# Filler products for TensorE in the pauses of the token norms of a four-layer block

### What is the reference?

```python
def first_block(x, c, ...):
    for layer in range(2):
        shift, scale, gate = split(silu(c) @ w_ada[layer] + b_ada[layer], 3)
        h = rmsnorm(x, g_pre[layer]) * (1.0 + scale) + shift
        y = even_mixer(h, ...) if layer == 0 else odd_mixer(h, ...)
        x = x + gate * rmsnorm(y, g_post[layer])

def second_block(x, c, ...):
    for i in range(2):
        sh1, sc1, g1, sh2, sc2, g2 = split(silu(c) @ ada_w[i] + ada_b[i], 6)
        h = modulate(rms_norm(x, norm1_g[i]), sh1, sc1)
        y = conformer_conv(h, ...) if i == 0 else hgrn2_mixer(h, ...)   # the first has silu(layer_norm(.)) inside
        x = x + g1 * y
        h = modulate(rms_norm(x, norm2_g[i]), sh2, sc2)
        x = x + g2 * (relu(h @ w1[i]) ** 2 @ w2[i])
    return rms_norm(x, final_g)
```

### What was edited?

A norm can be given `busy=(bank, counts)`. `keep_busy` then has TensorE multiply the identity with a constant table of 512 columns, in plain fp32, into a bank that nothing reads: `counts[0]` products ahead of the wait for the added-up squares (or, in a norm that sums chunk by chunk, as many of 256 columns after each sum), `counts[1]` after the last sum and ahead of the wait for the reciprocal root, and `counts[2]` after the spread. Nine norms get it.

```diff
@@ -644,6 +644,11 @@
                         nc.vector.scalar_tensor_tensor(lo, self.t[:, j % 2, :], self.bias(j), hi.bitcast(F32), ALU.add, ALU.subtract).then_inc(self.split.sem, 1)
 
 
+        def keep_busy(pe, number, n, columns=S):
+
+            for _ in range(n):
+                nc.tensor.matmul(bank[number][:, 0:columns], ident, tab("cos64", n=columns), start=True, stop=True)
+
         stat_column = itertools.cycle((96, 104, 112, 120))
 
         class TokenNorm(Stage):
@@ -651,7 +656,9 @@
 
 
 
-            def __init__(self, src, n, gain, made, added=0, hi=None, lo=None, bias=None, out=None, add=None, func=None, centered=False, scratch_kb=16, banks=(4, 5), mod=None):
+            def __init__(self, src, n, gain, made, added=0, hi=None, lo=None, bias=None, out=None, add=None, func=None, centered=False, scratch_kb=16, banks=(4, 5), mod=None, busy=None):
+                self.busy = busy
+                self.busy_before = bank_read.get(busy[0]) if busy else None
                 self.src = src if callable(src) else lambda k: src[:, k, :]
                 self.n, self.gain, self.added, self.hi, self.lo, self.bias = n, gain, added, hi, lo, bias
                 self.out, self.addto, self.func, self.centered, self.mod = out, add, func, centered, mod
@@ -680,10 +687,14 @@
 
             def pe_step(self, pe, i):
                 n, m = self.n, self.added
+                busy, counts = self.busy or (None, (0, 0, 0))
                 if i == 0:
                     for mark in self.before:
                         free_bank(pe, mark)
+                if i == (n if self.centered else n - 1 if m else 0):
+                    free_bank(pe, self.busy_before)
                 if m and i == n - 1:
+                    keep_busy(pe, busy, counts[0])
                     pe.wait_ge(self.added_up.sem, self.added_up.at(m - 1))
                     self.sum_block(0, self.total, True).then_inc(self.summed.sem, 1)
                     for k in range(m, n):
@@ -695,12 +706,15 @@
                         self.sum_block(NT, self.src(i), i == 0)
                     pe.wait_ge(self.squared.sem, self.squared.at(i + 1))
                     self.sum_block(0, self.sq[:, i % 2, :], i == 0 and not self.centered).then_inc(self.summed.sem, 1)
+                    keep_busy(pe, busy, counts[0], S // 2)
                 elif i == n:
+                    keep_busy(pe, busy, counts[1])
                     pe.wait_ge(self.rooted.sem, self.rooted.at(6 if self.centered else 2))
                     for b, columns in zip(self.banks, (self.root, self.mean)):
                         for j in range(NT):
                             last = nc.tensor.matmul(bank[b][:, j * P:(j + 1) * P], columns[:, j:j + 1].to_broadcast([P, P]), ident, start=True, stop=True)
                     last.then_inc(self.spread.sem, 1)
+                    keep_busy(pe, busy, counts[2])
 
             def act_step(self, act, i):
                 n, m = self.n, self.added
@@ -1267,7 +1281,7 @@
             def add(eng, b, t, j, half, free):
                 nc.vector.tensor_tensor(Y(t), b[:], Y(t), ALU.add).then_inc(free.sem, 1)
             y2 = Project(8, 4, P, HH, HL, [], add, evac_engine="dve", chunks=mla_out.done)
-            post = TokenNorm(Y, C, lambda k: GAIN[:, 8 + k:9 + k], y2.free, added=6, out=lambda k: XT[:, k, :], add=lambda k: XT[:, k, :])
+            post = TokenNorm(Y, C, lambda k: GAIN[:, 8 + k:9 + k], y2.free, added=6, out=lambda k: XT[:, k, :], add=lambda k: XT[:, k, :], busy=(7, (2, 1, 3)))
             post_gain = gate_gain(0)
             pre, pre_gain = odd_norm(post.normed)
             weave((y2, 0, 1), (ModBias(16, 44), 1.1, 1), (post_gain, 1.2, 1), (pre_gain, 1.3, 1), (post, 1.2, 1, 0, C + 1),
@@ -1277,7 +1291,7 @@
         def odd_norm(made):
 
             gains = mod_gain(1)
-            return TokenNorm(XT, C, lambda k: GAIN[:, k:k + 1], made, hi=HH, lo=HL, bias=lambda k: MOD[:, 24 + k:25 + k], banks=(5,)), gains
+            return TokenNorm(XT, C, lambda k: GAIN[:, k:k + 1], made, hi=HH, lo=HL, bias=lambda k: MOD[:, 24 + k:25 + k], banks=(5,), busy=(7, (1, 1, 2))), gains
 
         class HeadNorm(Stage):
 
@@ -1432,9 +1446,9 @@
             oh = lambda k: HH[:, k, :] if k < 4 else FH[:, k - 4, :]
             ol = lambda k: HL[:, k, :] if k < 4 else FL[:, k - 4, :]
             yp = Project(8, C, P, oh, ol, [(hn.split, 4)], plain_evac(Y, 0), chunks=[None] * 4 + [after(fox_out.done, k) for k in range(4)], ada=ada_next(range(7)))
-            post = TokenNorm(Y, C, lambda k: GAIN[:, 8 + k:9 + k], yp.free, added=6, out=lambda k: XT[:, k, :], add=lambda k: XT[:, k, :])
+            post = TokenNorm(Y, C, lambda k: GAIN[:, 8 + k:9 + k], yp.free, added=6, out=lambda k: XT[:, k, :], add=lambda k: XT[:, k, :], busy=(7, (2, 1, 3)))
             post_gain = gate_gain(1)
-            pre, pre_gain = second_norm(0, 0, post.normed, banks=(5,))
+            pre, pre_gain = second_norm(0, 0, post.normed, banks=(5,), busy=(7, (1, 1, 2)))
             weave((yp, 0, 1), (ModBias(44, 48), 1.1, 1), (post_gain, 1.15, 1), (post, 1.2, 1, 0, 8), (ModBias(48, 81), 7.2, 1), (pre_gain, 7.3, 1), (post, 8.3, 1, C, C + 1),
                   (post, 10, 1, C + 1, 2 * C + 2), (pre, 10.5, 1, 0, C + 1))
             return pre
@@ -1492,10 +1506,10 @@
                 if g < 3:
                     run(p2)
             if l == 0:
-                norm, gains = second_norm(1, 0, p2.free, added=6)
+                norm, gains = second_norm(1, 0, p2.free, added=6, busy=(7, (2, 1, 2)))
                 weave((p2, 0, 1), (ModBias(96, N_ADA), 4.1, 1), (gains, 4.2, 1), (lower_bounds(), 4.3, 1), (norm, 1.2, 1, 0, 8), (norm, 8.3, 1, 8, 9))
             else:
-                norm = TokenNorm(XT, C, lambda k: vec("final", k), p2.free, added=6, out=lambda k: XT[:, k, :])
+                norm = TokenNorm(XT, C, lambda k: vec("final", k), p2.free, added=6, out=lambda k: XT[:, k, :], busy=(7, (2, 1, 0)))
                 weave((p2, 0, 1), (norm, 1.2, 1, 0, 8), (norm, 8.3, 1, 8, 9), (norm, 9, 1, 9, 18))
             return norm
 
@@ -1580,10 +1594,10 @@
                     nc.vector.tensor_tensor(u, u, SG[:, half % 2, :], ALU.mult).then_inc(glu.sem, 1)
             pc = Project(16, C, P, HH, HL, [], conv_evac, dve_work=conv_work, chunks=n1.split, outer=2)
             conv = DepthwiseConv(U, Y, view(56, (2, 15, P)), glu, [9] * 7 + [15])
-            ln = TokenNorm(Y, C, lambda k: vec("ln_g", k), conv.made, hi=HH, lo=HL, bias=lambda k: vec("ln_b", k), func=ACT.Silu, centered=True, scratch_kb=40, banks=(6, 7))
+            ln = TokenNorm(Y, C, lambda k: vec("ln_g", k), conv.made, hi=HH, lo=HL, bias=lambda k: vec("ln_b", k), func=ACT.Silu, centered=True, scratch_kb=40, banks=(6, 7), busy=(3, (0, 2, 3)))
             weave((n1, 0, 0.1, C + 1, 2 * C + 2), (Do(None, None, pad), 1.9, 1), (pc, 2, 1), (conv, 3.3, 1), (ln, 6.4, 2, 0, 8), (ln, 20.5, 1, 8, 9))
             pr = Project(8, C, P, HH, HL, [], residual(48 + 16), evac_engine="dve", chunks=ln.split, ada=ada_next(range(7)), outer=3)
-            n2, gains = second_norm(0, 1, pr.free, added=6)
+            n2, gains = second_norm(0, 1, pr.free, added=6, busy=(7, (4, 1, 2)))
             weave((ln, 0, 0.1, C + 1, 2 * C + 2), (pr, 2, 1), (n2, 3.2, 0.2, 0, 3), (n2, 4.2, 1, 3, 8), (ModBias(81, 88), 7.2, 1), (gains, 7.3, 1), (n2, 8.3, 1, 8, 9))
             return n2
 
@@ -2164,7 +2178,7 @@
                     for l in range(len(LEVELS)):
                         run(Slot(H, 2 * h + d, l, woven, out))
             run(HgrnEnd(H))
-            n2, gains = second_norm(1, 1, pr.free, added=6)
+            n2, gains = second_norm(1, 1, pr.free, added=6, busy=(7, (4, 1, 2)))
             weave((pr, 2, 1), (gains, 2.1, 1), (n2, 3.2, 0.2, 0, 2), (n2, 4.2, 1, 2, 8), (n2, 10.3, 1, 8, 9))
             return n2
 
```

### What did one profiled run look like?

One profiled execution on the slowest core, in us unless ns is written; L12 is line 12 of the kernel. 1 busy time (PEld: TensorE's weight loads), 2 busy tenths in 40 slices (PEclk: granted clock), 3 DMA queues, 4 the chain that ended last, 5 costly groups with the idle time before them and its releaser, 6 DMA issues.

```text
span 2315.9 us, 26812 instructions
## 1 busy us (share of the span) xinstructions
PE 2162.4 (93%) x9974; PEld 1683.8 (73%) x9974; DVE 1483.2 (64%) x2643; ACT 924.7 (40%) x1737; POOL 13.4 (1%) x15
## 2 busy tenths in 40 slices
PE   3799999999899989988999999899999989999998
PEld 2565566776665776757788887688888867888886
DVE  6566675667445569976655655799999965433343
ACT  2333544344333343333332333566665643232231
POOL 1000000000000000000000000000000000000000
PEclk8999999799999979988999999899999998999998
DMA  7422212233212411103555554111111111333321
GB/s 306 147 108 77 77 51 91 85 134 114 105 55 91 145 37 46 55 1 136 202 180 181 200 173 145 46 55 55 46 55 55 54 39 57 108 99 92 100 91 55
DMA packets 65983, 228.75 MB, mean 99 GB/s; under 512 B 7104, under 2 KB 9280, under 8 KB 65728
## 3 DMA queue, kind: packets, MB, share of 16 engines
q1 hardware_dynamic: 65856, 227.05, 29.2%
HBM read 224.93 MB, written 2.10 MB: 98 GB/s over the span
## 4 chain that ended last, share of the span: by engine, by line
PE 77%; DVE 14%; DMA 3%; ACT 3%; issue 3%; SPq 0%; DVEq 0%; ACTq 0%
PE bank L377 20%; PE bank L379 19%; PE bank L378 19%; DVE arena L1554 5%; PE bank L1816 5%; DMA w_raw<-weights_dram 3%; PE bank L1008 3%; PE bank L1031 3%; PE bank L677 2%; DVE w_lo L315 1%; PE bank L1019 1%; DVE ada_raw L514 1%; PE bank L1853 1%; PE bank L702 1%; ACT w_hi L306 1%
## 5 line engine op out<-in xcount | busy, mean ns | idle before, releaser
L377 PE MATMUL bank<-h_hi,w_hi 128*128 128x512 f32 (+1 forms) x1616 | 670.7, 415 | 42.3 <-DVE h_lo L644 21.7
L379 PE MATMUL bank<-h_hi,w_lo 128*128 128x512 f32 (+1 forms) x1616 | 641.4, 397 | 0.0
L378 PE MATMUL bank<-h_lo,w_hi 128*128 128x512 f32 (+1 forms) x1616 | 639.7, 396 | 0.0
L306 ACT ACTIVATE w_hi<-w_raw 128x1024 fp32r<-128x1024 f32 (+3 forms) x293 | 291.4, 995 | 416.2 <-DMA w_raw<-weights_dram 243.1
L315 DVE TENSOR_TENSOR w_lo<-w_raw,w_hi 128x1024 fp32r<-128x1024 f32 (+3 forms) x290 | 333.0, 1148 | 183.5 <-ACT w_hi L306 183.0
L377 PEld LDWEIGHTS bank<-h_hi,w_hi 128*128 128x128 f32 (+1 forms) x1616 | 309.8, 192 | 123.8 <-issue 52.9
L379 PEld LDWEIGHTS bank<-h_hi,w_lo 128*128 128x128 f32 (+1 forms) x1616 | 308.6, 191 | 69.6
L378 PEld LDWEIGHTS bank<-h_lo,w_hi 128*128 128x128 f32 (+1 forms) x1616 | 310.2, 192 | 62.7 <-issue 4.4
L377 PE MATMUL bank<-a_hi_t,w_hi 128*128 128x512 f32 x512 | 203.1, 397 | 1.4 <-DVE a_lo_t L1482 1.4
L378 PE MATMUL bank<-a_lo_t,w_hi 128*128 128x512 f32 x512 | 203.0, 396 | 0.0
L379 PE MATMUL bank<-a_hi_t,w_lo 128*128 128x512 f32 x512 | 202.9, 396 | 0.0
(11 more groups left out here) (240 smaller groups left out, 2519.5 us busy)
## 6 DMA issues: line engine op xcount, KB each, us to landing
w_raw<-weights_dram SPq DMA_DIRECT2D x261, 512.0 KB, 4.3
ada_raw<-ada_dram SPq DMA_DIRECT2D x128, 512.0 KB, 3.6
arena<-ada_dram SPq DMA_DIRECT2D x8, 1024.0 KB, 16.6
w_raw<-weights_dram SPq DMA_DIRECT2D x16, 256.0 KB, 3.1
xT<-x_dram SPq DMA_DIRECT2D x1, 2048.0 KB, 10.1
out_dram<-xT SPq DMA_DIRECT2D x8, 256.0 KB, 2.2
tables<-tables_dram SPq DMA_DIRECT2D x1, 1536.0 KB, 19.8
w_raw<-weights_dram SPq DMA_DIRECT2D x8, 144.0 KB, 3.6
```

The source lines that it names most:

```text
L306: nc.scalar.activation(WH[:, slot, 0:w], RAW[:, raw, 0:w], ACT.Copy).then_inc(w_hi_ready, 1)
L377: nc.tensor.matmul(o, WH[:, slot, cols], self.hi(k), start=(k == 0), stop=False)
L378: nc.tensor.matmul(o, WH[:, slot, cols], self.lo(k), start=False, stop=False)
L379: last = nc.tensor.matmul(o, WL[:, slot, cols], self.hi(k), start=False, stop=(k == self.K - 1))
```

### How long did it take before?

| | |
|---|---|
| time, median of 3 runs | 2316.91 us (2315.34 to 2319.09) |
| the profiled execution: its own time, its span | 2317.73 us, 2315.9 us |
| PE (TensorE matmul) busy | 2162.4 us, 93% |
| DVE (VectorE) busy | 1483.2 us, 64% |
| ACT (ScalarE) busy | 924.7 us, 40% |
| mean granted TensorE clock | 0.951 |
| chain that ended last | PE 77%, DVE 14%, DMA 3%, ACT 3%, issue 3% |

### What was predicted before the run?

TensorE bounds the kernel outside the norms; at norms its clock halves. Projections 14, spreads 10, eight sums 7 and shorter sums 4 give 35 us, less 9: net 26 of 2316.9, so 2291 us, range 2276 to 2314.

### Did it help?

Run time stayed within half a per cent, down by 0.22%.

The changed kernel took 2314.67 us (median of 22 runs, 2304.38 to 2321.35) where the kernel before took 2318.91 us in the same sessions. The ratio is 0.9978, with a 95% interval of 0.9969 to 0.9986: 4 us, or 0.2%, faster. 26 us had been forecast.

The account below looks back on a forecast made before the run.

Parts of the forecast that it names:

- 3.4 us for the sums: Chunk-by-chunk norms behind a gated norm: each set of eight sums saves 3.4 us, the two sets 7 us.
- 2.3 on average for the projection behind: Projections behind six norms run some 27 us at clock 0.50; if the clock holds, half, 14 us, comes back.
- 1 for the spread: Spread of the root at a norm, 2.08 us for 8 records: ten spreads save 1 us each, 10 us.
- less 0.3: Product ahead of each spread outlasts its 0.57 us wait by 0.3 us or more; part of 9 us costs.
- sum plus half product just fits under VectorE's 1.38 us: Eight chunk-by-chunk sums: a sum and half-width filler, 0.9 + 0.44 us, fit within VectorE's 1.38 us per chunk.
- the evidence for holding: Clock rose to a mean of 0.63 while TensorE only spread a root, so full-width fp32 products may hold it.
- The rival: Between one-column sums clock stays 0.50, sixteen blocks take 1.72 + 0.88 us each; about 2330 us; slower given 0.11.
- half products: Fillers between one-column sums: fp32 products of half the columns, some 0.44 us each at full clock.

### Why was the prediction wrong?

**The time.** 26 us faster, 2291 us, had been forecast, with a range down from 2314. It was 4.2 us faster, ratio 0.9978 (0.9969 to 0.9986), at 2314.67 us. The direction held and the size did not. About 13 of the 26 us had been booked for the two norms of the next paragraph (at each 3.4 us for the sums, 2.3 on average for the projection behind and 1 for the spread, less 0.3).

**The main cause.** In each attention layer a norm follows the gated norm directly and is summed chunk by chunk; there a 256-column filler stands after each of eight sums and a 512-column one ahead of the spread. These fillers made the kernel slower. With them alone, and none in the other seven norms, it took 2329.33 us where the kernel before took 2319.49 us, 9.8 us more. With all the others and without them it took 2303.04 us, 16.4 us less than before, where the whole change gave 4.2 and 5.5 us in two comparisons. With only the ones between the sums and ahead of the spread taken out it took 2301.41 us, and the changed kernel 2315.28 us in the same session: 13.9 us, and no run of the one as slow as any of the other.

**The step that failed: "sum plus half product just fits under VectorE's 1.38 us".** A block is the sum of one chunk and the filler of 256 columns behind it. It was worked out for clock 1.00 (0.9 + 0.44 us), and the clock was taken to hold. It held for three blocks, which ran in 1.32 to 1.36 us, and in the fourth it fell to 0.50. From there a block took 2.56 us against 1.72 us without a filler. The eight sums, booked as 3.4 us shorter at each place, came out 1.1 us longer (14.9 against 13.8 us), and the fillers ahead of the spread, booked at 0.3 us, cost 2.1: the spread began 2.7 us after the last sum instead of 0.6. The 256-column fillers did not hold the clock at all: it fell 5.2 and 5.0 us after the first sum at the two places, and with these fillers taken out 4.7 and 4.5 us after it. That their thinness let it go is shown by doubling them to 512 columns. Then the clock was 1.00 through both places, and the kernel took 2309.71 us, some 4 to 5 us less than the changed one, although TensorE had more to do.

**The weakest assumption was the evidence for holding.** The clock had been seen to rise during a spread, which is a stretch of 128-column products back to back. That said nothing of a mix in which one-column sums stand between fillers. The trace of the kernel before had a warning: the 64 records of the one-column sums filled TensorE without a gap for 13.79 us, and the clock stayed at 0.50.

**The rival came nearer in kind than in size.** The way to the other side that the prediction named had said that the half products would be too thin, and that each block would take 1.72 + 0.88 us. That is what was measured behind the fall (2.56 us), and in every block when only these two norms had fillers. Its time, 2330 us, took no gain from the other norms into account; 2329 us is what the two norms gave alone.

**What was right.** The other seven norms gained 16.4 us. A spread went from 2.08 to 1.05 us where the clock held. The projection behind the norm of the first attention layer won back 2.8 us and that at the second place 1.7 us, by matched VectorE instructions, against 2.3 us booked on average. In the norm ahead of the last feed-forward part the four products ahead of the sums kept the clock at 1.00 throughout, and the place got 3.1 us shorter. Not every place did: in the norm behind the convolution two products stand ahead of the spread and ran at half clock, 3.6 us (1019.09 to 1022.65) where the wait had been 1.6.

**That it is the clock and not the order.** With every filler cut to one column, order and waits the same, the kernel took 2329.47 us against 2319.49 us, 10 us slower, at mean clock 0.947 against 0.948. Even such a filler, at half clock, adds 0.43 us to the chain of the sums. The runs also show how time and clock go together: the kernel before took 2312.24 us in a run with mean clock 0.952 and 2328.28 us in one with 0.944, about 2 us for 0.001. A line through 19 of its runs gives 1.7 us. The changed kernel's mean clock is 0.015 higher, which by that line would be some 25 us, an estimate. It doesn't carry over: the kernel without fillers in the two norms has nearly the same mean clock, 0.964 against 0.963, and gained 16.4 us and not 4 to 6. The mean counts clock that is raised in a pause, or while a filler runs, like clock that speeds up needed work.

**Where runs differ.** The place where the clock turns isn't fixed to an instruction. In one profile of the changed kernel it fell, at the first of the two norms, during the fourth filler, in the other toward the end of the fourth sum. The times of one kernel spread from 2304.38 to 2321.35 us, at mean clocks of 0.959 to 0.967. The Trainium skill, page "TensorE: Matmul & The Clock Gate", section "What's actually happening", says that the activity window runs freely and isn't reset by the kernel, so that the same kernel sees different numbers of slow products. These profiles agree.

**What stays open.** Between the changed kernel and the one without fillers in these two norms lie 11.6 us of measured time, but only 3.6 us of it, and 4.4 in the second profile of the changed kernel, stand at the two places. The kernel with 512 columns between the sums is even shorter at these places than the one with no fillers there (7.4 against 4.3 us less than before) and took 6.7 us more in all. So that the fillers cost this much is shown, and where all of it is paid is not; nor is the cost of those between the sums told apart from that of the one ahead of the spread. One stretch elsewhere, from 450 to 808 us, was 3.0 and 9.9 us longer in the two profiles of the changed kernel than before, but also 5.4 us in the profile of the kernel without those fillers and 0.2 us shorter in that of the kernel with only the two products after the spread. The mean clock from 600 to 680 us was 0.89 before, 0.85 and 0.77 in the two of the changed kernel, 0.79 and 0.91 in the other two. The kernel without those fillers had the longer stretch too and was fast all the same, so this stretch does not explain the 11.6 us. Profiles differ by as much without a cause in the code: ahead of the first filler, where the kernels run the same instructions, the profile of the changed kernel was 3.9 us longer than that of the kernel without the fillers in the two norms.

### What carries over to other kernels?

Filler products paid here as a group where most of them stood in real pauses, around sums made in one go and after a spread. Between links of a chain they are a bet on the clock: price each filler at both clock levels, and where at the low one it no longer fits the pace of the engine that feeds TensorE, leave it out. Making it long enough to hold the clock helped too, but less (2309.71 against 2303.04 us). Then read the granted clock at every place where fillers were put, not the mean.

### What did the runs show of the hardware?

- One-column fp32 sums back to back, 64 records in 13.8 us, kept TensorE without a gap and at clock 0.50. With a 256-column fp32 product after each sum the clock still fell in the fourth of eight blocks; with 512 columns it stayed at 1.00 through all eight (13.1 us), at both places. Without any product between, it fell at about the same time as with 256 columns: 4.5 to 5.2 us after the first sum in either case.
- A one-column fp32 product isn't free: its two records took about 0.2 us at clock 1.00 (a sum of eight records in 0.8 us, 409.74 to 410.55) and 0.43 us at 0.50, though it has a single column. In the window from 402 to 404 us of the changed kernel the weight loads alone fill the time (20 records in 2.00 us).
- A 512-column fp32 product took 0.86 to 0.94 us at clock 1.00. The Trainium skill, page "FP8 and Floating Point Precision", section "TensorE Precision Notes", lists true FP32 as four passes through the array, of which 512 columns at 2.4 GHz would take 0.85 us, an estimate; the trace agrees.
- Mean clock and time of one kernel go together from run to run: in the kernel before 0.001 of mean clock went with 1.7 us.
